# RWKV-7 recurrence on one core: ScalarE's own part of the key placed behind the two copies of the second inverse level

## The chip, the cores and the metric

The kernel runs on one core of a Trainium2 chip. The metric is the device time in microseconds of one launch. Five engines work at the same time, each with its own queue that it takes strictly in order: PE (TensorE, the matrix multiplier), ACT (ScalarE), DVE (VectorE), POOL (GpSimd) and SP, which only starts transfers here. They wait for each other through semaphores, counters that one engine raises and another waits on. PSUM, the memory into which PE writes, has eight banks of 128 x 512 float32 values.

## The reference

A decoder trunk of two layers over 512 tokens of width 1024: one layer with an RWKV-7 time mix, one with dilated attention; both also attend to 256 memory tokens and end in a gated MLP. The change lies in the time mix:

```python
p = h @ a_w_in                      # r, k, v and three small inner projections
xs = p + (prev - p) * mu            # token shift: prev is p one token earlier
kk = heads(k * k_k);  kk = kk / max(norm(kk), 1e-12)
k = k * (1 + (a - 1) * k_a)
def step(S, inp):                   # for each of 12 heads, token after token
    sa = einsum('bhvk,bhk->bhv', S, -kk_t)
    S = S * w_t + sa * (kk_t * a_t) + v_t * k_t
    return S, einsum('bhvk,bhk->bhv', S, r_t)
```

The token shift splits into p * (1 - mu), called the own part below, and the neighbour's part, prev * mu.

## The kernel before

The kernel keeps features on the 128 partitions and tokens along the free dimension. The twelve heads are worked on as six pairs, so that a pair of 64 features each fills the 128 partitions. The 512 tokens are cut into eight chunks of 64, and inside a chunk the token after token update is replaced by a triangular system whose inverse is built by doubling, in five levels v = 0 to 4.

**The pipeline over pairs.** `step(j, front, back, post)` is written out for each engine and for j = 0 to 7, without a loop on the chip. In step j an engine does the front of pair j (projections r, k, v, decay, token shift), the back of pair j - 1 (inverse and state) and the post part of pair j - 2 (norm of the output y). All three are there for j = 2 to 5. Step 1 has no post part, step 0 neither back nor post, step 6 no front.

**One level of the inverse.** PE multiplies (`inverse_y`, 32 small matmuls into two banks, semaphore `cx_mm` once per bank), ACT copies each bank to SBUF (its own `inverse_y`, two copies of 128 x 256, semaphore `y1_sb`), PE multiplies again (`inverse_d`, waits for the copies, semaphore `dx_mm`), and DVE adds the product to the inverse and transposes it (`inverse_add`, semaphores `dx_add` and `xt_tr`). The next level's `inverse_y` on PE waits for `dx_add`, its `inverse_d` for `xt_tr`. Behind each level PE does two quarters of the projections of r, k and v (`fill`, six matmuls of 128 x 512 each); their weights are split into a high and a low part by POOL (semaphore `q_split`).

**The key.** When PE has done quarter 3 (semaphore `krv_mm`, between level 0 and level 1), ACT may write the own part of the key into `kx` (`own_part`, L1380, semaphore `own`). DVE then adds the neighbour's part (`shifted`, L1772, waits for `own`, raises `shifted`). On ACT follow `kkr` (L1433, waits for `shifted`) and its square (L1437, semaphore `kk_sq`); POOL (`bb`, L2253) waits for `kkr`. In DVE's queue `shifted` stands directly ahead of `inverse_add(j, 1)`. PE's quarter 8 writes the key's bank again and so waits for `shifted`.

**Nothing is scheduled by a planner.** The order on each engine is the order in which the code is written. Most of the recurrence's tiles are views of one SBUF tensor, `arena`, which is why the profile names so many operands `arena`. L1222 is the helper `copy`, L1219 the helper `root` (square root), L543 the helper that issues every matmul.

Of the kernel before, what the change touches and what calls it, by code (L numbers as in the profile page):

```python
# [132 lines left out]
def trunk(nc, xT, memT, consts, params, ropes, masks, w_small, w_mem, w_pairs, w_ring, outT):  # L133
    ctx = ExitStack()
    with ctx:
# [5 lines left out]
        def sem(name):  # L141
            if name not in made:
                made[name] = ctx.enter_context(nc.semaphore(name))
            return made[name]
# [199 lines left out]
        def flat(a):  # L344
            return a.rearrange("p a b -> p (a b)")
# [871 lines left out]
        def _(act):  # L1217
            def root(out, in_, count, eps):
                return nc.scalar.activation(out, in_, ACT.Sqrt, bias=eps, scale=1.0 / count)  # L1219

            def copy(out, in_):
                return nc.scalar.activation(out, in_, ACT.Copy)  # L1222
# [101 lines left out]
            def mem_exps(l, c):  # L1324

                g = RES * l + c
                b = mem_banks[l][0]
                for hh in range(2):
                    act.wait_ge(sem("ma_nb"), 2 * g + hh + 1)
                    if hh == 0 and c >= 2:  # L1330
                        act.wait_ge(sem("ma_tr"), 2 * g - 2)
                    for i in range(2):
                        k = 2 * hh + i
                        nc.scalar.activation(mem_slots(l, c)[:, k, :], bank[b + hh][:, i * NMEM:(i + 1) * NMEM], ACT.Exp,
                                             bias=stat[:, 4 + k:5 + k], scale=mem_scale_at(l, i, c, hh),
                                             accum_out=stat[:, 8 + k:9 + k]).then_inc(sem("ma_exp"), 1)

            def mem_turned_out(l, c):

                g = RES * l + c  # L1340
                b = mem_banks[l][1]
                if c:
                    act.wait_ge(sem("ma_o"), g)
                for t in range(2):
                    act.wait_ge(sem("ma_tr"), 2 * g + t + 1)
                    copy(mem_turned[l][:, t, :, :], bank[b + t][:, :].rearrange("p (h u) -> p h u", u=P)).then_inc(sem("ma_pt"), 1)

            def mem_output(l, c):

                g = RES * l + c  # L1350
                act.wait_ge(sem("ma_o"), g + 1)
                for i in range(2):
                    q = copy(mem_result(l, i, c), bank[mem_banks[l][2]][:, i * P:(i + 1) * P])
                q.then_inc(sem("ma_y"), 1)
# [8 lines left out]
            def inverse_y(j, v):  # L1363
                for hh in range(2):
                    act.wait_ge(sem("cx_mm"), 2 * (LEVELS * j + (v + 1 - LEVELS)) + hh - 1)
                    copy(flat(Y1[:, hh, :, :]), bank[Y_BANKS[hh]][:, hh * CP * CHUNK:(hh + 1) * CP * CHUNK]).then_inc(sem("y1_sb"), 1)
# [12 lines left out]
            def own_part(dst, b, j, k, sig):  # L1379
                nc.scalar.activation(dst, bank[b][:, :], ACT.Identity, scale=dcol(j, k)).then_inc(sem(sig), 1)  # L1380

            def step(j, front, back, post):
# [34 lines left out]
                if post:  # L1417
                    act.wait_ge(sem("y_sum"), 2 * j - 2)
                    root(ysd, ysd, HD, lnx_eps).then_inc(sem("y_sd"), 1)
                if front:  # L1420
                    act.wait_ge(sem("krv_mm"), 3 * j + 1)
                    if back:
                        act.wait_ge(sem("rk"), j)
                    own_part(kx, KRV_BANKS[0], j, MUK, "own")
                    if not back:
                        mem_output(0, 0)
                        mem_turned_out(0, 1)
                        mem_exps(0, 3)
                if back:
                    inverse_y(j, 1)  # L1430
                if front:
                    act.wait_ge(sem("shifted"), 3 * j + 3)
                    nc.scalar.activation(kkr, kx, ACT.Identity, scale=pcol(j, KKP)).then_inc(sem("kkr"), 1)  # L1433
# [76 lines left out]

            act.wait_ge(sem("zeroed"), 1)
            step(0, True, False, False)
            step(1, True, True, False)
            for j in range(2, PAIRS):
                step(j, True, True, True)
# [936 lines left out]
```

## Time and profile before

| | |
|---|---|
| time, median of 3 runs | 1380.22 us (1378.97 to 1380.69) |
| time of the profiled execution | 1376.75 us |
| span of the profiled execution, first to last instruction | 1374.7 us |
| granted clock of TensorE, mean | 0.999 of full |
| PE busy | 1332.9 us, 97% of the span |
| ACT busy | 573.8 us, 42% |
| DVE busy | 761.1 us, 55% |
| POOL busy | 380.0 us, 28% |
| own parts (L1380) | 18, median 684 ns, between 87.6 and 340.8 us |

How to read it: "busy" counts the time in which an engine has an instruction in work. The median of the runs is 3.47 us above the profiled execution; the three runs themselves lie within 1.72 us. Matmuls overlap in the records, so that a row's duration may be longer than the distance to the next row.

### The profile page before, as it was taken

The numbers are of one execution on the slowest core, as the hardware profiler recorded it, in microseconds if no ns is written. First come the engines' busy times: TensorE is split into PE (matmuls) and PEld (weight loads), VectorE is DVE, ScalarE is ACT, GpSimd is POOL, SyncE is SP. The second block draws the span as 40 slices with busy tenths as digits, with TensorE's granted clock in tenths as the row PEclk, the third lists the DMA queues.
The fourth block names the chain that finished last, engine by engine and source line by source line (L and its number), as shares of the span: only waits on it lengthen the run. The fifth ranks groups of instructions, "written<-read, shape, count | busy, mean of one in ns | idle before, by whom it ended". The sixth has DMA issues, their size and how long they took to land.

```text
span 1374.7 us, 24418 instructions
## 1 busy us (share of the span) xinstructions
PE 1332.9 (97%) x9730; PEld 1075.3 (78%) x9730; DVE 761.1 (55%) x1030; ACT 573.8 (42%) x915; POOL 380.0 (28%) x350
## 2 busy tenths in 40 slices
PE   6999999999999999999999999999999999999999
PEld 5877777777657888888888887876778888888887
DVE  3873556555446666436665326365577663366642
ACT  6563435534234444214444434355554441244421
POOL 3458567657442111001110134522021110011100
PEclk9999999999999999999999999999999999999999
DMA  7100111011311333322233233422033332222331
GB/s 310 47 33 18 52 36 51 19 48 39 140 59 66 99 100 115 100 76 92 92 110 111 70 105 109 116 70 92 2 92 93 106 121 94 76 92 93 125 111 38
DMA packets 31909, 117.39 MB, mean 85 GB/s; under 512 B 4048, under 2 KB 5840, under 8 KB 30928
## 3 DMA queue, kind: packets, MB, share of 16 engines
q1 hardware_dynamic: 31824, 116.17, 25.9%
q8 instruction: 64, 1.05, 0.3%
q14 instruction: 21, 0.17, 0.0%
HBM read 110.91 MB, written 2.10 MB: 82 GB/s over the span
## 4 chain that ended last, share of the span: by engine, by line
PE 86%; ACT 3%; DVE 3%; issue 2%; POOL 1%; ACTq 0%; DVEq 0%; POOLq 0%
PE bank L543 84%; PE bank L842 1%; PE bank L1144 1%; DVE b_lo L1733 1%; PE bank L665 0%; ACT arena L1222 0%; ACT L1219 0%; ACT L1412 0%; DVE in_lo L1733 0%; ACT w_hi L1222 0%; PE bank L1066 0%; DVE sm_second L2082 0%; DVE arena L1725 0%; DVE x L1974 0%; ACT arena L1380 0%
## 5 line engine op out<-in xcount | busy, mean ns | idle before, releaser
L543 PE MATMUL bank<-in_hi,w_hi 128*128 128x512 f32 x704 | 274.9, 390 | 0.9 <-DVE in_lo L1733 0.9
L543 PE MATMUL bank<-in_hi,w_lo 128*128 128x512 f32 x704 | 273.9, 389 | 0.0
L543 PE MATMUL bank<-in_lo,w_hi 128*128 128x512 f32 x704 | 273.9, 389 | 0.0
L1222 ACT ACTIVATE w_hi<-ring 128x1024 fp32r<-128x1024 f32 (+1 forms) x144 | 162.3, 1127 | 236.6 <-PE bank L543 236.6
L2300 POOL TENSOR_TENSOR z_raw<-silu,conv 128x512 f32<-128x512 f32 x40 | 51.6, 1289 | 537.8 <-DVE conv L2017 503.4
L1711 DVE TENSOR_TENSOR w_lo<-ring,w_hi 128x1024 fp32r<-128x1024 f32 (+1 forms) x124 | 165.2, 1332 | 61.6 <-ACT w_hi L1222 61.2
L543 PE MATMUL bank<-arena 64*64 64x64 f32 (+4 forms) x4220 | 175.6, 237 | 14.9 <-ACT arena L1222 4.1
L543 PEld LDWEIGHTS bank<-arena 64*64 64x64 f32 (+2 forms) x4220 | 149.3, 136 | 50.6 <-issue 40.5
L543 PEld LDWEIGHTS bank<-in_hi,w_hi 128*128 128x128 f32 x704 | 132.1, 188 | 29.5 <-DVE in_lo L1733 1.4
L543 PEld LDWEIGHTS bank<-in_lo,w_hi 128*128 128x128 f32 x704 | 132.1, 188 | 27.9 <-issue 0.5
L543 PEld LDWEIGHTS bank<-in_hi,w_lo 128*128 128x128 f32 x704 | 132.1, 188 | 27.4
L2017 DVE SCALAR_TENSOR_TENSOR conv<-up_raw,par,conv 128x511 f32<-128x511 f32 (+1 forms) x176 | 131.8, 749 | 18.0 <-DVE conv L2017 9.8
L543 PE MATMUL bank<-z_hi,w_hi 128*128 128x512 f32 x352 | 137.4, 390 | 0.1
L543 PE MATMUL bank<-z_hi,w_lo 128*128 128x512 f32 x352 | 137.0, 389 | 0.0
L543 PE MATMUL bank<-z_lo,w_hi 128*128 128x512 f32 x352 | 137.0, 389 | 0.0
L1974 DVE TENSOR_TENSOR x<-bank,x 128x512 f32<-128x512 f32 x48 | 33.1, 690 | 118.8 <-PE bank L543 118.8
L1222 ACT ACTIVATE arena<-bank 128x256 f32<-128x256 f32 (+1 forms) x114 | 53.2, 476 | 109.1 <-PE bank L543 96.6
L1564 ACT ACTIVATE conv<-up_raw,par 128x512 f32<-128x512 f32 x88 | 71.2, 809 | 41.0 <-DVE up_raw L2009 40.5
L543 PE MATMUL bank<-h_hi,q_hi 128*128 128x512 f32 x176 | 75.1, 427 | 12.6 <-POOL q_lo L2191 12.6
L1711 DVE TENSOR_TENSOR z_lo<-z_raw,z_hi 128x512 f32 (+1 forms) x44 | 30.5, 692 | 97.3 <-ACT z_hi L1222 97.3
L1222 ACT ACTIVATE z_hi<-z_raw 128x512 f32 (+1 forms) x44 | 27.8, 632 | 133.0 <-POOL z_raw L2300 122.2
L2191 POOL TENSOR_TENSOR q_lo<-ring,q_hi 128x256 fp32r<-128x256 f32 x88 | 74.3, 846 | 29.6 <-ACT q_hi L1222 23.8
(235 smaller groups left out, 2098.6 us busy)
## 6 DMA issues: line engine op xcount, KB each, us to landing
ring<-w_ring SPq DMA_DIRECT2D x120, 512.0 KB, 3.5
ring<-w_ring SPq DMA_DIRECT2D x32, 704.0 KB, 4.1
ring<-w_pairs SPq DMA_DIRECT2D x18, 512.0 KB, 3.8
arena<-w_mem SPq DMA_DIRECT2D x2, 2048.0 KB, 20.6
b_turn<-b_raw SPq DMA_DIRECT2D x48, 64.0 KB, 2.0
y<-xT SPq DMA_DIRECT2D x2, 1024.0 KB, 8.1
arena<-w_ring SPq DMA_DIRECT2D x4, 512.0 KB, 4.2
x<-xT SPq DMA_DIRECT2D x1, 2048.0 KB, 9.2
```

Source lines behind the costliest of these rows:

```text
L543: return nc.tensor.matmul(out, lhsT, rhs, start=first, stop=last, skip_group_check=True)
L842: q = nc.tensor.transpose(bank[b][:, c * P:(c + 1) * P], src(c), ident)
L1144: m = nc.tensor.transpose(psum[:, 4:7, :].rearrange("p b t -> p (b t)")[:, at:at + P], sm[n % 3][:, b, q * P:(q + 1) * P], ident)
L1222: return nc.scalar.activation(out, in_, ACT.Copy)
L1564: nc.scalar.activation(conv[:, 2 * b + s, :], up_raw[:, 2 * b + s, :], ACT.Identity, scale=tap(l, tile, 2), bias=tap(l, tile, 3)).then_inc ...
L1711: V.tensor_tensor(dst, src, high.bitcast(F32), ALU.subtract).then_inc(sem(sig), 1)
L1733: V.scalar_tensor_tensor(out=lo[:, k, :], in0=x[:, k, :], scalar=col(gain + k), in1=hi[:, k, :].bitcast(F32), op0=ALU.mult, op1=ALU.subtra ...
L1974: V.tensor_tensor(x[:, m, :], bank[out_bank(e, m)][:, :], x[:, m, :], ALU.add).then_inc(sem("x_up"), 1)
L2017: V.scalar_tensor_tensor(out=c[:, lag:T], in0=u[:, 0:T - lag], scalar=tap(l, 2 * p + (2 * HALF * half + s), 2 - lag), in1=c[:, lag:T], op0 ...
L2191: G.tensor_tensor(q_lo[:, w, :], src, q_hi[:, w, :].bitcast(F32), ALU.subtract).then_inc(sem("q_split"), 1)
L2300: G.tensor_tensor(z_raw[:, b, :], silu[:, b, :], conv[:, 2 * b + 1, :], ALU.mult).then_inc(sem("z_raw"), 1)
```

## The change

Two lines move in the ACT queue's code. In every step with a back part the two copies of level 1 now stand ahead of the key's own part, which was ahead of them. Nothing is added or removed, and no other engine's queue changes.

```diff
                 if post:
                     act.wait_ge(sem("y_sum"), 2 * j - 2)
                     root(ysd, ysd, HD, lnx_eps).then_inc(sem("y_sd"), 1)
+                if back:
+                    inverse_y(j, 1)
                 if front:
                     act.wait_ge(sem("krv_mm"), 3 * j + 1)
                     if back:
                         act.wait_ge(sem("rk"), j)
                     own_part(kx, KRV_BANKS[0], j, MUK, "own")
...
                         mem_output(0, 0)
                         mem_turned_out(0, 1)
                         mem_exps(0, 3)
-                if back:
-                    inverse_y(j, 1)
                 if front:
                     act.wait_ge(sem("shifted"), 3 * j + 3)
                     nc.scalar.activation(kkr, kx, ACT.Identity, scale=pcol(j, KKP)).then_inc(sem("kkr"), 1)
```

The ACT queue in step 1, the only step with front and back but no post. A minus is the kernel before, a plus the changed one; the two copies are `L1222 ... x2`, the own part of the key is L1380, `kkr` L1433 and its square L1437.

```order
 L1413 ACTIVATE arena<-arena 128x520
 L1222 ACTIVATE arena<-bank 128x8x64 [waits w1_mm]
+L1222 ACTIVATE arena<-bank 128x256 [waits cx_mm] x2
 L1380 ACTIVATE arena<-bank,derived 128x512 [waits rk,krv_mm]
-L1222 ACTIVATE arena<-bank 128x256 [waits cx_mm] x2
 L1433 ACTIVATE arena<-arena,par 128x512 [waits shifted]
 L1437 ACTIVATE arena<-arena 128x512 [waits kkss_mm,kkr]
```

The own part moved behind two copies that wait for PE's product of level 1, and behind it there is still `kkr`.

The same queue in step 2; steps 3, 4 and 5 read alike. L1219 is the square root of the post part with the load of its table ahead of it.

```order
 L1219 ACT_TABLE_LOAD
 L1219 ACTIVATE arena<-arena,epsb 128x8 [waits y_sum]
+L1222 ACTIVATE arena<-bank 128x256 [waits cx_mm] x2
 L1380 ACTIVATE arena<-bank,derived 128x512 [waits rk,krv_mm]
-L1222 ACTIVATE arena<-bank 128x256 [waits cx_mm] x2
 L1433 ACTIVATE arena<-arena,par 128x512 [waits shifted]
 L1437 ACTIVATE arena<-arena 128x512 [waits kkss_mm,kkr]
```

Here the copies moved up to the square root, and what stood between them is now behind them.

DVE's queue in step 2, the same rows in both kernels: the shift L1772 waits for `own`, and the addition L1828 and the transpose L1832 of level 1 stand behind it.

```order
L1867 RECIPROCAL arena<-arena 128x8 [waits y_sd]
L1869 TENSOR_TENSOR arena<-arena 128x512 [waits y_rc]
L1772 SCALAR_TENSOR_TENSOR arena<-bank,par,arena 128x511 [waits own]
L1828 TENSOR_TENSOR arena<-bank,arena 128x64x4 [waits dx_mm]
L1832 STREAM_TRANSPOSE arena<-arena 128x512 [waits dx_add]
L1883 TENSOR_TENSOR arena<-arena 128x512 [waits shifted,kkr,fa]
```

Nothing moved here; what moved is the time at which `own` is raised for the third row.

## Rows read from the trace of the kernel before

**Rows 1.** Page, the chain that ended last: shares of the span by engine

```profile
PE 86%; ACT 3%; DVE 3%; issue 2%; POOL 1%; ACTq 0%; DVEq 0%; POOLq 0%
```

**Rows 2.** The chain that ended last, in step 2: start us, duration us, what

```profile
173.25 0.30 ACT arena L1219
173.55 0.57 ACT arena L1380
174.12 0.28 ACT arena L1222
174.40 0.14 issue
```

**Rows 3.** Timeline, PE: start us, us, instruction, [idle before <-releaser]

```profile
172.56 1.15 PE L543 MATMUL bank<-arena 64*64 64x64 f32 x32
174.54 1.12 PE L543 MATMUL bank<-arena 64*64 64x32 f32 x32 [0.83 <-ACT arena L1222]
...
178.99 2.38 PE L543 MATMUL bank<-arena 64*64 64x64 f32 x64
...
317.73 1.12 PE L543 MATMUL bank<-arena 64*64 64x32 f32 x32 [0.83 <-ACT arena L1222]
```

**Rows 4.** Timeline, ACT, step 2, from the own part on

```profile
173.45 0.67 ACT L1380 ACTIVATE arena<-bank,derived 128x512 f32<-128x512 f32 x1
174.02 0.65 ACT L1222 ACTIVATE arena<-bank 128x256 f32<-128x256 f32 x2
176.01 0.73 ACT L1433 ACTIVATE arena<-arena,par 128x512 f32<-128x512 f32 x1 [1.34 <-DVE arena L1772]
...
179.72 0.85 ACT L1222 ACTIVATE arena<-bank 128x256 f32<-128x256 f32 x2 [2.32 <-PE bank L543]
180.47 0.77 ACT L1445 ACTIVATE arena<-bank,par 128x512 f32<-128x512 f32 x1
```

**Rows 5.** Timeline, DVE, step 2: what stands around the shift L1772

```profile
173.82 1.50 DVE L1869 TENSOR_TENSOR arena<-arena 128x512 f32<-128x512 f32 x1
175.24 0.74 DVE L1772 SCALAR_TENSOR_TENSOR arena<-bank,par,arena 128x511 f32<-128x511 f32 x1
175.90 0.41 DVE L1828 TENSOR_TENSOR arena<-bank,arena 128x256 f32<-128x256 f32 x1
176.34 0.71 DVE L1832 STREAM_TRANSPOSE arena<-arena 128x512 f32<-128x512 f32 x1
```

**Rows 6.** Timeline, step 1: PE, ACT and DVE around the same place

```profile
125.24 2.38 PE L543 MATMUL bank<-arena 64*64 64x64 f32 x64
...
130.53 2.38 PE L543 MATMUL bank<-arena 64*64 64x64 f32 x64
...
125.34 0.69 ACT L1380 ACTIVATE arena<-bank,derived 128x512 f32<-128x512 f32 x1 [0.72 <-PE bank L543]
125.97 0.85 ACT L1222 ACTIVATE arena<-bank 128x256 f32<-128x256 f32 x2
...
131.26 0.85 ACT L1222 ACTIVATE arena<-bank 128x256 f32<-128x256 f32 x2 [3.03 <-PE bank L543]
...
126.06 0.75 DVE L1772 SCALAR_TENSOR_TENSOR arena<-bank,par,arena 128x511 f32<-128x511 f32 x1 [2.48 <-ACT arena L1380]
127.65 0.42 DVE L1828 TENSOR_TENSOR arena<-bank,arena 128x256 f32<-128x256 f32 x1 [0.84 <-PE bank L543]
```

**Rows 7.** Timeline, POOL, step 2: a split, a mask, a later split

```profile
172.82 0.72 POOL L2191 TENSOR_TENSOR q_lo<-ring,q_hi 128x256 fp32r<-128x256 f32 x1
173.50 1.26 POOL L2227 TENSOR_TENSOR arena<-arena,cst 128x512 f32<-128x512 f32 x1
...
178.96 0.73 POOL L2191 TENSOR_TENSOR q_lo<-ring,q_hi 128x256 fp32r<-128x256 f32 x1
```

**Rows 8.** Timeline, PE, late in steps 1 and 2: idle that nothing released

```profile
155.69 1.09 PE L543 MATMUL bank<-arena 64*64 64x64 f32 x30 [0.91 <-issue]
...
203.46 1.96 PE L543 MATMUL bank<-arena 64*64 64x64 f32 x60 [1.15 <-issue]
```

## The prediction, written before the changed kernel ran

> **What bounds the kernel now.** I read the page's chain first [rows 1]: 86% of the span goes through PE, so a microsecond counts only where PE stands still. Then the chain of the recurrence in order of time [rows 2]. In step 2 it leaves PE and runs through ACT: the square root at 173.25 us, the own part of the key for 0.57 us, the first of the two copies of level 1, then PE again after 0.14 us of issue. So the moved instruction itself lies on the path that sets the end. Third, PE's timeline [rows 3] says what this costs: the 32 matmuls of `inverse_y(2, 1)` start at 172.56 and end at 173.71, the 32 of `inverse_d(2, 1)` start at 174.54, with 0.83 us of idle that an ACT copy ended. The same gap stands in steps 3, 4 and 5 (the last one at 317.73, again 0.83): four gaps in all. Fourth, the two neighbours of the moved instruction, ACT and DVE [rows 4, 5], and last the same place in step 1 [rows 6], which looks different.
>
> **The copies in steps 2 to 5.** No work is added or removed; only start times move. Before, the own part starts at 173.45 and the first copy at 174.02, so the own part takes 0.57 us of ACT's queue (it is 0.67 long, and the next instruction starts before it ends) [rows 4]. After, the first copy takes the place at 173.45, if PE's product is there. Is it? Where the copy does wait for PE, at level 2, it starts at 179.72, 0.73 us after PE began that level at 178.99 [rows 3, 4]; in step 1 the distance is again 0.73 (125.24 to 125.97) [rows 6]. For level 1 of step 2 this makes 172.56 + 0.73 = 173.29, earlier than 173.45. So the copy isn't held and PE starts 0.57 us sooner, at 173.97, with 0.26 us of idle left. Bounds for this term: ACT might start the copy only when the square root has ended (173.25 + 0.30 = 173.55 [rows 2]), a gain of 0.47; it cannot start it before the product is ready, at 173.29, a gain of 0.73. I take 0.57, because the own part does follow the square root at that distance now.
>
> The second copy waits for the second bank, which is complete when the 32 matmuls end, at 173.71. It is no new wait for PE, whose first 16 matmuls of `inverse_d` fill about 0.56 us (half of 1.12 [rows 3]) and so last to 174.53, while the copy is over at about 174.14, if it takes what is left of the pair of 0.85 us after its first 0.42 [rows 4].
>
> At this place I hold the trace against a rule. The chain has the own part at 0.57 us [rows 2]. The Trainium skill (ScalarE: Activation LUTs, What ACT_TABLE_LOAD costs) gives an ACTIVATE 186 ns plus 0.833 ns per element, about 93 ns more per pointer operand, and an overlap of 93 ns with its neighbour; for 512 elements and one pointer this is an estimate of 706 - 93 = 613 ns, by which the sum below would be 2.45 us. The trace has the row, and I use the row.
>
> **The own part after its move.** It is issued behind the second copy. At level 2 the instruction behind a pair of waiting copies starts 0.75 us after the first of them (179.72 to 180.47) [rows 4], that is about 1.48 us after PE began the level. So in step 2 it starts at 172.56 + 1.48 = 174.04 instead of 173.45, 0.6 us late. DVE's shift can start 0.72 us after an own part starts (125.34 to 126.06 [rows 6]), so at 174.76. But DVE is occupied until 175.24 by L1869 of the post part, 1.50 us long [rows 5]: 0.48 us of cover. The shift, the addition of level 1 at 175.90, the transpose, and `kkr` at 176.01 keep their times. If L1869 did not cover it, the addition would be up to about 0.6 us late, and that too would be hidden, see next.
>
> **Does the gain live on behind the gap?** PE now reaches level 2 at 178.99 - 0.57 = 178.42. It needs the addition of level 1 (175.90 + 0.41 = 176.31 [rows 5]): 2.1 us of slack. From POOL it needs the mask, done at 174.76, and the splits: that of quarter 5 not before `inverse_d` of level 1 ends (174.54 + 1.12 - 0.57 = 175.09; done at 173.54), that of quarter 7 not before level 2 ends (178.42 + 2.38 = 180.80; done at 179.69) [rows 3, 7]: 1.1 us of slack or more, as these are the earliest moments. ACT's copies of level 2 waited 2.32 us for PE [rows 4], so they move with PE, and `yln` (L1445) and what follows on DVE with them. Nothing that stays in place is in the way, so each step should hand on 0.57 us. The later ring transfers are started by semaphores that PE raises and move too. From the last step to the end PE carries the chain [rows 1].
>
> **Step 1.** There is no post part, ACT is free early, and the copies start at 125.97, exactly when PE's product allows [rows 6]; the 64 matmuls of the level take 2.38 us without a gap of the kind above. Moving the own part behind them gains nothing. It starts at 125.24 + 1.48 = 126.72 instead of 125.34, 1.38 us late. The shift starts at 127.44 and delays the addition from 127.65 to 127.44 + 0.66 = 128.10 (0.66 is the distance of the two in [rows 5]). PE wants it at 130.53: 2.0 us of slack are left after the addition's 0.42. `kkr` and its square end some 2 us after the shift begins, near 129.6, ahead of ACT's next copies at 131.26 [rows 6]. Cost: nothing, hidden by PE's quarters 4 and 5. Step 6 has no own part, so nothing changes there.
>
> **The sum.** 4 x 0.57 = 2.28 us less, with bounds 4 x 0.47 = 1.9 and 4 x 0.73 = 2.9. The span of the profiled execution goes from 1374.7 to 1372.4, its time from 1376.75 to 1374.5. The median of the runs stands 3.47 above that execution; taken off the median, 1380.22 - 2.28 gives 1377.9 us, or 0.17% less. A difference of 0.2%, here 2.76 us, is about what a measurement of this kernel can tell from no change, so the likeliest outcome lies just inside "the same".
>
> **Rivals.**
>
> *The gain is a little larger, beyond 0.2%.* Two ways. The copies start as early as the product allows, the upper bound, 2.9 us: 1377.3. Or the 0.57 us also moves PE out of one of its stalls: late in steps 1 and 2 it stands idle for 0.91 and 1.15 us for which no semaphore is named [rows 8], while the same code in steps 3 and 4 runs without. If one of 1.15 goes, 2.28 + 1.15 = 3.4: 1376.8. Against it: nothing in the profile ties the stalls to these times. The Trainium skill (Runtime: NRT & Kernel Launch, Instruction fetch mechanics) has instruction fetch run ahead of the engine, mostly hidden; if these stalls are fetches, rows 8 speak against "hidden", and no row here names their cause.
>
> *The gain is lost again.* The same stalls work the other way: if PE arrives sooner only to wait longer for whatever stalls it, up to 0.57 us is lost in each of the steps that have a stall, or a new one of 1.15 us comes up. One new stall leaves 1.1 us of gain, 1379.1; two leave nothing, 1380.2. For it: steps 1 and 2 have such stalls and steps 3 and 4, with the same code, have none, so they aren't fixed by the code alone.
>
> *The move does nothing.* If the square root, and not the own part, held the copies, or if the second copy set PE's restart, the gap would stay: 1380.2. Against it is the chain, which names the own part with 0.57 us.
>
> *Slower.* The shift now sits behind two copies that wait for PE, and DVE's addition of level 1 sits behind the shift, so that a loop closes: PE, ACT, DVE, PE. It decides only when the addition ends later than 178.42 in steps 2 to 5, or than 130.53 in step 1. That takes a further delay of 2.1 us on top of the 0.48 of cover, or 2.0 in step 1; each microsecond beyond is paid up to five times. With 1.0 us beyond the slack in all five steps it costs 5.0, less the 2.28 gained: 2.7 us, 1382.9, the point at which it would read as slower; with 2.0 us it would be 1387.9. I see no row that long between own part and addition.
>
> **How the numbers follow.** Forecast, 1.9 to 2.7 us gained: 0.55. Larger gain, past 2.76: 0.27. Lost wholly or in part, and no effect: 0.13. Slower by over 0.2%: 0.05. So faster 0.27, within 0.2% 0.68, slower 0.05. The range runs from 1376.1 (upper bound of the gap and one stall of 1.15 gone: 1380.22 - 2.92 - 1.15) to 1380.4, where nothing is gained, rounded up for the runs' scatter; what it leaves out is the slower case and some scatter.
>
> **What would show it.** In the changed trace PE's idle before `inverse_d(j, 1)` in steps 2 to 5 falls from 0.83 to about 0.26 us; the copies follow the square root by 0.20 us; the own part starts about 0.6 us later there and 1.4 us later in step 1; DVE's addition of level 1 keeps its place against the square root; in step 1 it is 0.45 us later, and PE's level 2 doesn't move against level 1. The distance from one step to the next shrinks by 0.57 us, apart from the stalls. I am wrong if the idle shrinks and the steps don't, if PE waits for DVE at level 2, or if the copies start later than 0.3 us behind the square root.

## The result and the profile after

| | before | changed |
|---|---|---|
| median of 20 runs | 1378.57 us (1374.27 to 1380.69) | 1375.0 us (1373.35 to 1379.44) |
| ratio | | 0.9982, 95% interval 0.9974 to 0.9990 |
| profiled execution: time, span | 1376.75, 1374.7 us | 1375.58, 1373.5 us |
| TensorE's mean granted clock in it | 0.999 | 0.999 |

The change makes the kernel 0.18% faster, 2.5 us, where 0.17% was forecast. The absolute time was missed all the same: 1375.0 lies 2.9 us below the forecast of 1377.9 and 1.1 below the range. The base was wrong, not the mechanism. The before column shows it: over 20 runs the old kernel's median is 1378.57 us, not the 1380.22 of the first three. The 2.5 us come from the ratio, which needn't be that of the two medians; these lie 3.6 us apart.

First the chain of the changed kernel in step 2, in the form of [rows 2]. L1380 is gone from it; the copy follows the square root directly.

```profile
174.33 0.30 ACT arena L1219
174.63 0.28 ACT arena L1222
174.91 0.14 issue
```

PE's timeline, to be held against [rows 3]:

```profile
173.64 1.15 PE L543 MATMUL bank<-arena 64*64 64x64 f32 x32
175.04 1.12 PE L543 MATMUL bank<-arena 64*64 64x32 f32 x32 [0.26 <-ACT arena L1222]
...
179.48 2.38 PE L543 MATMUL bank<-arena 64*64 64x64 f32 x64
...
316.56 1.12 PE L543 MATMUL bank<-arena 64*64 64x32 f32 x32 [0.26 <-ACT arena L1222]
```

The idle before the second product of level 1 is 0.26 us in all four steps, where it was 0.83 (0.84 in step 3). Level 2 starts 5.84 us after level 1 began (179.48 - 173.64), before it was 6.43. ACT and DVE in the same step, to be held against [rows 4, 5]:

```profile
174.53 0.68 ACT L1222 ACTIVATE arena<-bank 128x256 f32<-128x256 f32 x2
175.11 0.68 ACT L1380 ACTIVATE arena<-bank,derived 128x512 f32<-128x512 f32 x1
177.09 0.72 ACT L1433 ACTIVATE arena<-arena,par 128x512 f32<-128x512 f32 x1 [1.29 <-DVE arena L1772]
...
174.90 1.49 DVE L1869 TENSOR_TENSOR arena<-arena 128x512 f32<-128x512 f32 x1
176.31 0.74 DVE L1772 SCALAR_TENSOR_TENSOR arena<-bank,par,arena 128x511 f32<-128x511 f32 x1
176.97 0.41 DVE L1828 TENSOR_TENSOR arena<-bank,arena 128x256 f32<-128x256 f32 x1
```

Counted from the square root, the copies start after 0.20 us, the own part after 0.78 (before 0.20), the shift after 1.98 (before 1.99) and `kkr` after 2.76 (before 2.76): the long multiplication L1869 covers the later own part. Step 1, against [rows 6]:

```profile
126.87 2.38 PE L543 MATMUL bank<-arena 64*64 64x64 f32 x64
132.13 2.38 PE L543 MATMUL bank<-arena 64*64 64x64 f32 x64
...
128.35 0.68 ACT L1380 ACTIVATE arena<-bank,derived 128x512 f32<-128x512 f32 x1
...
129.06 0.75 DVE L1772 SCALAR_TENSOR_TENSOR arena<-bank,par,arena 128x511 f32<-128x511 f32 x1 [3.85 <-ACT arena L1380]
129.73 0.41 DVE L1828 TENSOR_TENSOR arena<-bank,arena 128x256 f32<-128x256 f32 x1
```

Counted from the start of level 1 the own part is 1.38 us later (1.48 against 0.10) and the addition 0.45 (2.86 against 2.41), but level 2 follows after 5.26 us, before 5.29. The late stalls of PE, against [rows 8]:

```profile
156.74 1.09 PE L543 MATMUL bank<-arena 64*64 64x64 f32 x30 [0.39 <-issue]
...
204.03 1.96 PE L543 MATMUL bank<-arena 64*64 64x64 f32 x60 [1.27 <-issue]
```

They are still there, of another length. To see the gain without them I measure from the last own part of step 0 (L1380) to the square root of step 7 (L1219) and take off the idle marked "issue" in steps 1, 2 and 5: before 400.00 - 108.05 - 2.30 = 289.65 us, after 398.77 - 109.67 - 1.92 = 287.18. That is 2.47 us less, 0.62 a step. The span of the profiled execution fell by only 1.2 us, and not by the 2.3 forecast: with its stalls this stretch is 2.85 us shorter (291.95 against 289.10), but it began 1.62 us later (109.67 against 108.05), behind work that the change doesn't touch.

### The profile page after: what moved, and what is told of

Same layout as the page of the kernel before. It is cut to its first block, busy times and chain, and to the rows that moved or that the text cites. A ratio compares the mean times of both kernels' runs of the same rounds, so it can differ in the third digit from the quotient of the medians.

```text
span 1373.5 us, 24418 instructions
## 1 busy us (share of the span) xinstructions
PE 1333.5 (97%) x9730; PEld 1076.0 (78%) x9730; DVE 762.6 (56%) x1030; ACT 574.1 (42%) x915; POOL 380.7 (28%) x350
## 4 chain that ended last, share of the span: by engine, by line
PE 86%; ACT 3%; DVE 3%; issue 2%; POOL 1%; ACTq 0%; DVEq 0%; POOLq 0%
PE bank L543 84%; PE bank L842 1%; PE bank L1144 1%; DVE b_lo L1733 1%; PE bank L665 0%; ACT arena L1222 0%; ACT L1219 0%; ACT L1412 0%; DVE in_lo L1733 0%; ACT w_hi L1222 0%; PE bank L1066 0%; DVE sm_second L2082 0%; DVE arena L1725 0%; DVE x L1974 0%; PE bank L852 0%
## 5 line engine op out<-in xcount | busy, mean ns | idle before, releaser
L1222 ACT ACTIVATE w_hi<-ring 128x1024 fp32r<-128x1024 f32 (+1 forms) x144 | 162.2, 1126 | 236.6 <-PE bank L543 236.6
L1222 ACT ACTIVATE arena<-bank 128x256 f32<-128x256 f32 (+1 forms) x114 | 53.4, 476 | 106.6 <-PE bank L543 94.2
L1222 ACT ACTIVATE z_hi<-z_raw 128x512 f32 (+1 forms) x44 | 27.8, 633 | 132.9 <-POOL z_raw L2300 122.1
```

## Experiments

Twelve runs follow, two of them repeats, each against runs of the kernel before on the same chip. "That stretch" is the one just defined, stalls taken off.

**The base.** The kernel before, unchanged.

> The kernel before, unchanged, timed as if it were a change. It measures the base and the scatter, on which the forecast's absolute time and range rested. If the forecast missed because it started from a median of three runs that was high by chance, this median lies nearer 1378.6 us (20 runs) than 1380.2 (three runs), single runs scatter over some 5 us, and the ratio is 1.000 within 0.001. If the base is 1380.2 and the later runs were the exception, it comes out near 1380.

Measured: 1377.71 us median of 12 runs (1374.85 to 1380.70), beside 1377.22 of 27; ratio 0.9999 (0.9989 to 1.0009). That stretch took 289.53 us. So 1380.22 was a high draw. Much of the difference from run to run goes with TensorE's clock. Two 5 us windows of the unchanged kernel in that execution; the columns are the length of the window, the busy time of PE, PEld, DVE, ACT and POOL, the granted clock of TensorE, the DMA's share and its GB/s:

```profile
800.00:805.00 5.00, 5.00 (x31) 4.46 (x31) 0.91 (x5) 2.54 (x4) 2.36 (x1) 0.84 0.21 52
805.00:810.00 5.00, 5.00 (x20) 4.03 (x19) 0.00 (x0) 1.63 (x3) 0.00 (x0) 0.81 0.22 88
```

The same windows of the changed kernel, in an execution (`change_again`, below) with a mean clock of 1.000:

```profile
800.00:805.00 5.00, 5.00 (x24) 4.17 (x25) 0.54 (x3) 1.29 (x4) 0.41 (x1) 1.00 0.35 105
805.00:810.00 5.00, 5.00 (x28) 4.25 (x27) 1.46 (x3) 1.24 (x3) 2.38 (x1) 1.00 0.14 29
```

In the unchanged kernel's execution the clock falls from 2.4 to 1.2 GHz for part of the time: 5 x 0.16 + 5 x 0.19 = 1.75 us lost. No idle stands ahead of this fall, as PE is busy all 5.00 us; the execution with the full clock does the same work there. The execution with `w1_copy_behind` (below) has such a fall in two other places, each behind an idle of PE that every kernel has (1.79 and 2.64 us, ended by DVE):

```profile
850.00:860.00 10.00, 9.91 (x42) 8.10 (x43) 5.50 (x14) 2.54 (x5) 3.60 (x2) 0.83 0.45 129
950.00:960.00 10.00, 9.98 (x90) 7.67 (x92) 8.60 (x19) 6.45 (x13) 0.00 (x0) 0.83 0.00 0
```

All 91 runs of the old kernel for which the mean clock is known, on three chips, and the 31 of the change, sorted by it (median us, number of runs):

| mean granted clock | 1.000 | 0.999 | 0.998 | 0.996 |
|---|---|---|---|---|
| before | 1375.5 (10) | 1376.7 (22) | 1378.3 (53) | 1380.0 (6) |
| changed | 1372.6 (2) | 1374.3 (9) | 1375.0 (12) | 1378.1 (7) |

(One more run of the change had 0.997 and 1375.1 us.) From a full clock to 0.996 the time grows by 4.5 and 5.5 us, beside a range of 6.7 us of all 91 runs. The clock isn't the whole of it: the 53 runs at 0.998 alone lie between 1375.7 and 1380.7. At equal clock the change is 2.9, 2.4, 3.3 and 1.9 us faster.

**Which steps gain.** The copies go ahead of the own part in step 1 alone, or in steps 2 to 5 alone. The cut below has the first; the second swaps the two conditions. (In step 6, which has no own part, the place makes no difference.)

```diff
-                if back:
+                if back and not post:
+                    inverse_y(j, 1)
                 if front:
...
-                if back:
+                if back and not (not post):
                     inverse_y(j, 1)
```

> The copies stand ahead of the own part in step 1 alone, in steps 2 to 5 behind it as before. Theory (only the steps with a square root gain): no gain, ratio 1.000; PE's idle before the level 1 product stays 0.83 us in steps 2 to 5, the own part of step 1 starts about 1.4 us later. Rival (the gain comes from every step alike): a fifth of the 2.5 us gained, 0.5 us, and a gap that changes in step 1.

Measured: ratio 1.0003 (0.9995 to 1.0012), idle 0.84 us in steps 2 to 5, that stretch 289.49 us: no gain and no cost. The interval alone would still allow the rival's 0.5 us; the unchanged idle and stretch don't.

> The copies stand ahead of the own part in steps 2 to 5 alone. Theory: the whole gain, ratio 0.998, idle 0.26 us four times, and step 1 as in the kernel before. Rival (step 1 contributes or costs): a ratio that differs from the full change's by 0.5 us or more, and a step 1 that is longer or shorter by that than in the full change.

Measured: ratio 0.9966 (0.9953 to 0.9979), better than expected by 2 us, although that stretch took 287.08 us, within 0.1 of the full change. It had only five runs, and their mean clocks were 1.000 four times and 0.999. I repeated it beside the change.

> The change itself once more, beside the next one on the same chip. Theory: ratio 0.9982 within 0.001, and within it runs of a full mean clock lie near 1373 us and those of 0.998 near 1375, so that the clock sets most of the scatter.

> The move in steps 2 to 5 alone once more. It came out at 0.9966, 2 us better than the whole change, in five runs with a mean clock of 0.999 to 1.000. Theory (that was the clock in 800 to 960 us, not the step 1): with more runs the ratio is that of the change beside it within 0.001, and at equal clock the two agree within 0.5 us. Rival (the move costs some 2 us in step 1): the ratio stays near 0.9966 and is 2 us better at equal clock.

Measured: the change 0.9985 (0.9973 to 0.9996), steps 2 to 5 alone 0.9977 (0.9968 to 0.9985), medians 1374.27 and 1374.18 us; that stretch 287.09 and 287.14. The runs of the change at full clock lie at 1372.6 us and those at 0.998 at 1374.2, near the 1373 and 1375 expected. At equal clock, all runs of each kernel pooled, steps 2 to 5 alone lie at 1372.7, 1373.4 and 1374.6 us for 1.000, 0.999 and 0.998, the change at 1372.6, 1374.3 and 1375.0. So in the recurrence the two are the same, and the 2 us went with the clock. The expected 0.5 us at equal clock was missed at 0.999 (0.9 us), with five and nine runs; I take it for scatter, but that isn't settled.

**What stands ahead of the copies is paid.** The old order, with one, two or three more instructions like the own part ahead of it, which write to a new tile `spare`:

```diff
                     if back:
                         act.wait_ge(sem("rk"), j)
+                    for i in range(3 if back else 0):
+                        nc.scalar.activation(spare[:, i, :], bank[KRV_BANKS[0]][:, :], ACT.Identity, scale=dcol(j, MUK))
                     own_part(kx, KRV_BANKS[0], j, MUK, "own")
```

> The old order with three more instructions like the own part (0.57 us each in ACT's queue) right ahead of it in steps 1 to 5; they write to a spare tile and their results are not used. Theory (the copies are paid by what stands ahead of them): PE's idle grows from 0.83 to 0.83 + 1.71 = 2.54 us in steps 2 to 5 and to about 1.7 in step 1; the sum is 4 x 1.71 + 1.65 = 8.5 us more, ratio 1.006. Rival (PE's quarters and the other engines absorb most of it, and the 2.5 us gained came from elsewhere): under 3 us more.

Measured: ratio 1.0115 (1.0100 to 1.0130), 15.9 us (14.4 by the medians, the figure that the next expectation uses), where 8.5 were expected. The idle came out as worked out: 2.57, 2.57, 2.58 and 2.58 us, and 1.80 in step 1. PE's timeline in step 4:

```profile
280.28 1.12 PE L544 MATMUL bank<-arena 64*64 64x32 f32 x32 [2.58 <-ACT arena L1223]
...
282.25 0.63 PE L544 MATMUL bank<-h_hi,q_lo 128*128 128x512 f32 x1
282.68 0.63 PE L544 MATMUL bank<-h_hi,q_hi 128*128 128x512 f32 x1
...
285.31 0.39 PE L544 MATMUL bank<-h_lo,q_hi 128*128 128x512 f32 x1
285.54 0.39 PE L544 MATMUL bank<-h_hi,q_lo 128*128 128x512 f32 x1
...
330.82 1.12 PE L544 MATMUL bank<-arena 64*64 64x32 f32 x32 [2.58 <-ACT arena L1223]
```

The windows around the same place, with the granted clock as the third column from the right:

```profile
275.00:280.00 5.00, 2.70 (x40) 2.02 (x38) 1.80 (x3) 4.97 (x9) 4.84 (x7) 1.00 0.00 0
280.00:285.00 5.00, 4.72 (x41) 3.94 (x42) 2.35 (x4) 1.76 (x4) 2.49 (x4) 0.66 0.01 3
285.00:290.00 5.00, 4.89 (x79) 4.13 (x78) 1.39 (x2) 1.44 (x3) 4.79 (x5) 1.00 0.00 0
```

After the idle the matmuls start 0.43 us apart and then again 0.23: the granted clock fell to 1.2 GHz and rose again, 5 x 0.34 = 1.7 us lost in this window. On the path it cost 1.5: from this product to that of step 5 it takes 50.54 us (280.28 to 330.82), before it took 47.29 (270.44 to 317.73), and 1.75 of the 3.25 more are idle. The same happened in steps 2, 3 and 5, which makes some 6 us beside 8.8 of idle and so the 14.5 us between the two profiled executions (1391.21 against 1376.75). The sum of 8.5 left the clock out.

> The old order with one more instruction like the own part ahead of it in steps 1 to 5, to a spare tile, its result not used. PE's idle should be 1.40 us in steps 2 to 5 and about 0.6 in step 1, 2.9 us more in all. Theory (a longer idle costs its length as long as TensorE's clock stays at its upper level, and three more cost 14.4 us instead of 8.6 because the clock fell after idles of 2.6 us): granted clock 1.00 from 110 to 400 us, ratio 1.002. Rival (the excess of the three is a cost of each added instruction, 5.8 / 3 = 1.9 us each): 4.8 us more, ratio 1.0035, with a full clock.

Measured: ratio 1.0021 (1.0011 to 1.0031), 2.9 us, idle 1.42 us four times. The rival's 1.0035 lies outside the interval. But a full clock was expected and wasn't kept: in step 3 it fell after 1.42 us of idle, in step 4 it did not. The windows of these two steps:

```profile
220.00:230.00 10.00, 8.58 (x87) 6.77 (x86) 4.61 (x7) 5.84 (x11) 9.14 (x12) 0.83 0.01 2
...
270.00:280.00 10.00, 8.47 (x135) 6.97 (x133) 4.42 (x6) 6.19 (x13) 9.70 (x12) 1.00 0.01 2
```

> The same with two more instructions, results not used; idle 1.97 us in steps 2 to 5 and about 1.2 in step 1, 5.7 us more by idle alone. Theory: ratio 1.004 plus 1.8 us for each step after whose idle the granted clock falls, which the windows of the trace must show; with none 1.004, with four 1.0095. Rival (cost by added instruction): 9.6 us, ratio 1.007, with a full clock.

Measured: ratio 1.0073 (1.0053 to 1.0093), idle 1.99 to 2.00 us. In the profiled execution the clock fell after the idle of step 3 alone, to 0.83 in both 10 us windows there: a fall twice as long, 3.4 us. The two theories can't be told apart by the ratio; the granted clocks of the six runs speak against the rival, which needs 9.6 us more with a full clock: 1383.2 us at 0.998, 1386.2 at 0.995, 1388.7 at 0.994, 1392.7 at 0.990. Those at 0.998 are 4.9 us above the old kernel's at that clock (1378.3), half of the rival's price.

**How far the loop is from closing.** The new order with three or seven such instructions between the copies and the own part. The fourth to seventh write over rows of `spare` again and each waits for an earlier one of them, on a semaphore of their own; the own part still came 3.98 us later, as expected.

> The new order with the same three instructions ahead of the own part, behind the copies; results not used. The own part is 1.71 us later. Theory (0.48 us of cover by DVE's long multiplication and 2.1 us of slack before PE's level 2, 2.0 in step 1): addition of level 1 is 1.2 us later, PE never waits for it, the gain of the change stays, ratio about 0.998. Rival (the loop PE, ACT, DVE, PE is already nearly closed): PE waits for DVE before level 2, and the gain is lost.

Measured: ratio 0.9985 (0.9976 to 0.9994), the gain is kept; that stretch took 287.15 us. The addition of level 1 in step 4, and PE's level 2:

```profile
272.02 0.41 DVE L1831 TENSOR_TENSOR arena<-bank,arena 128x256 f32<-128x256 f32 x1
...
273.29 2.38 PE L544 MATMUL bank<-arena 64*64 64x64 f32 x64
```

The addition ends at 272.43, 0.86 us ahead of PE. By the prediction's slack, 2.1 - (1.71 - 0.48) = 0.87.

> The new order with seven such instructions, 3.99 us later own part; results not used. Theory (the loop closes past 2.6 us in steps 2 to 5 and past 2.0 in step 1): PE waits about 1.4 us before level 2 in steps 2 to 5 and about 2.0 in step 1, together 7.6 us more than the change, ratio to before about 1.004. Rival (slack is larger than the rows said, or PE's later waits absorb it): ratio below 1.000.

Measured: ratio 1.0094 (1.0076 to 1.0112), 15.4 us more than the change instead of 7.6. PE's waits before level 2 of steps 1 and 5:

```profile
132.71 1.15 PE L544 MATMUL bank<-arena 64*64 64x64 f32 x32 [2.14 <-DVE arena L1833]
...
336.19 1.15 PE L544 MATMUL bank<-arena 64*64 64x64 f32 x32 [1.54 <-DVE arena L1833]
```

They are 2.14 and four times 1.53 or 1.54, as worked out from the slack (2.0 and 1.4). The rest goes with the clock again, which fell in steps 1, 2 and 3 but not in 4 and 5, to 0.71 and 0.77 in the two 10 us windows at the wait of step 1: 10 x 0.29 + 10 x 0.23 = 5.2 us.

**Better orders.** Two ways to take the 0.26 us that are left. First the copy of W1, which stood ahead of the square root's table load, goes behind the level's copies:

```diff
-                if back:
-                    act.wait_ge(sem("w1_mm"), j)
-                    copy(WA[:, :, :, 0, :], ...).then_inc(sem("w1_sb"), 1)
...
                 if back:
                     inverse_y(j, 1)
+                    act.wait_ge(sem("w1_mm"), j)
+                    copy(WA[:, :, :, 0, :], ...).then_inc(sem("w1_sb"), 1)
```

> On top of the change the copy of W1 (128x512, ahead of the square root's table load) goes behind the two copies of level 1, ahead of the own part. Theory (ACT's queue still holds the copies for the 0.26 us that is left): idle falls to about 0.10 us, as the product is ready 0.16 us before the copies start now; 4 x 0.16 = 0.6 us less than the change, ratio about 0.9977 to before. Rival (PE's product sets the copies by now): nothing more. Rival of the slower side (the own part, 0.6 us later again, makes DVE's shift and level 2 late): PE waits for DVE at level 2; by theory the shift is at most 0.1 us later and hidden by 2 us.

Measured: ratio 0.9976 (0.9965 to 0.9987). In the chain of step 4 PE now runs on with only the hand-over of 0.11 us between its products:

```profile
262.06 5.14 PE bank L543 x76
267.20 0.11 issue
267.31 4.07 PE bank L543 x44
```

That stretch took 286.62 us, 0.5 to 0.6 less than the change, nearly the 0.6 expected. The intervals of the two ratios overlap, so the time alone doesn't tell them apart.

Second, the square root and its table load go behind the copies instead:

```diff
-                if post:
-                    act.wait_ge(sem("y_sum"), 2 * j - 2)
-                    root(ysd, ysd, HD, lnx_eps).then_inc(sem("y_sd"), 1)
                 if back:
                     inverse_y(j, 1)
+                if post:
+                    act.wait_ge(sem("y_sum"), 2 * j - 2)
+                    root(ysd, ysd, HD, lnx_eps).then_inc(sem("y_sd"), 1)
```

> On top of the change the square root of the post part and its table load go behind the copies. Theory: the copies start as soon as the product is ready, idle about 0.10 us, a gain of 0.16 us a step; but the square root ends 2.2 us later, so DVE's multiplication, the shift and the addition of level 1 are about 2.2 us later, at 178.5 on the scale of the old step 2, where PE wants it at 178.3: about 0.2 us lost a step. Together as the change, within 0.5 us. Rival (the table load is hidden, no cost at all): 0.6 us less than the change. Rival (the loop closes hard, as the yn rows are also late for PE's transposes): over 2 us more than the change.

Measured: ratio 0.9984 (0.9975 to 0.9994), but that stretch is 286.59 us, 0.6 less than the change (287.18 and 287.09): the first rival by the trace, while the time doesn't tell it from the theory. The loss of 0.2 us a step didn't come, because DVE was quicker than before. DVE, POOL and PE in step 4:

```profile
270.83 0.70 DVE L1869 TENSOR_TENSOR arena<-arena 128x512 f32<-128x512 f32 x1
...
272.11 0.41 DVE L1828 TENSOR_TENSOR arena<-bank,arena 128x256 f32<-128x256 f32 x1
...
270.94 1.75 POOL L2227 TENSOR_TENSOR arena<-arena,cst 128x512 f32<-128x512 f32 x1
...
273.07 2.38 PE L543 MATMUL bank<-arena 64*64 64x64 f32 x64
```

L1869 took 0.70 us instead of 1.49, so the addition ended at 272.52, 0.55 ahead of PE. With the old 1.49 it would have ended 0.24 behind, as expected.

## Why the prediction was right and where it was wrong

- **The moved instruction lies on the path, four times.** Right: idle 0.83 to 0.26 in steps 2 to 5, nothing in step 1 alone, all of it in steps 2 to 5 alone.
- **0.57 us a gap, 2.28 in all.** Right in kind, slightly small: 0.62 a step, 2.4 to 2.5 in all by the traces, by the ratios 2.5 (1.4 to 3.6) and 2.1 (0.6 to 3.7). The idle itself shrank by 0.57 or 0.58. That 0.18% came out where 0.17% was forecast is closer than the interval (0.10% to 0.26%) can vouch for.
- **The own part is covered.** Right, 0.78 us after the square root as against 0.20, and the shift unmoved. The slack of 2.6 us behind it was right to 0.15: three more instructions left 0.86 us, seven closed the loop by 1.54 (expected 1.4).
- **Step 1 costs nothing.** Right, 1.38 and 0.45 us later as worked out.
- **The rivals.** The stalls did come out otherwise (0.39 and 1.27 instead of 0.91 and 1.15), but they do in every execution: in seven executions of kernels that share the code around it, the one of step 1 was 0.23 to 1.02 us. "If one of 1.15 goes" had no ground in the change. A gain past 2.76 us is inside the interval of the ratio; the trace's 2.47 speaks against it.
- **The step that failed** is "taken off the median, 1380.22 - 2.28 gives 1377.9 us", and the range with it. It took a median of three runs for the kernel's time and let only the gain vary, with scatter allowed at the top end alone. The sign was on the page: the profiled execution, the same program, had 1376.75, 3.47 us less, more than the whole gain. Of the 2.9 us by which 1377.9 was high, 1.65 are the base (1380.22 against 1378.57). With the base right and the gain unchanged the forecast would have been 1376.3, and the measured time would still be 1.3 lower. Of these 1.3 us 0.2 are the gain (2.5 by the ratio, not 2.28); the rest is the scatter of the medians, which lie 3.6 us apart. How the runs of the two kernels were shared out over the clock levels may be behind it, but that isn't shown, as the clocks of those 20 old runs are not known. The old kernel's own runs go from 1374 to 1381 us; less the gain, the lower end of the range had to be near 1372.
- **The price of "slower"** was too low. "Each microsecond beyond is paid up to five times" left out the clock: the loop closed by 1.5 to 2.1 us cost 15.4, where the waits themselves add up to 8.3.

## What to carry to other kernels

In an in-order queue on the critical chain, what stands ahead of the instruction that another engine waits for is paid in full, at the distance to the next start (0.57 us), not at its duration (0.67), until the next producer is the last one. Before moving something back, count the cover and slack it has on its new path; rows of one trace gave them here to 0.15 us. Put a small gain to a ratio, not to a median of three runs, and ask first what the kernel's own runs scatter by.

## What the runs showed of the hardware

**An idle PE can cost more than its length.** A fall to 1.2 GHz mostly costs 1.5 to 1.8 us, but 3.4 behind the idle of 1.99 us, as much at 950 us in `copies_ahead_of_root`, and 5.2 behind the idle of 2.14. Beside the copies of level 1 it followed an idle of 0.83 us in none of four steps, of 1.42 in one of four, of 2.0 in one of four, of 1.80 not in the one there was, and of 2.57 in all four; before level 2 an idle of 1.54 in two of four and of 2.14 in the one there was (each in one profiled execution). So it is not fixed by the idle's length alone, and what else decides was not tried. The Trainium skill (TensorE: Matmul & The Clock Gate, HAM oscillation — how this bites in real kernels) describes waits for a transfer between bursts of matmuls that bring the lower clock back at every repeat; the four of four after 2.57 us agree, though here it is ScalarE that PE waits for, and the idles of 1.42 to 2.0 us show repeats that are spared. Such falls also come at some of three places between 800 and 960 us, two behind an idle and one, at 803 us, behind none. The mean clock that they lower goes with 4.5 of the 6.7 us by which the unchanged kernel's runs differ.

**DVE and POOL slow each other, and the order decides which.** In the old step 2 POOL's L2227 began at 173.50 and took 1.26 us, and DVE's L1869, begun at 173.82 [rows 5, 7], took 1.50. With L1869 first (270.83) it took 0.70 and L2227 (270.94) 1.75. It is alike in steps 2 to 5 of each: 1.49 to 1.51 us for L1869 in both kernels, where POOL is first, 0.69 to 0.77 in `copies_ahead_of_root` and `w1_copy_behind`, where DVE is. The Trainium skill (SBUF — State Buffer, Who interferes with whom) has a DVE instruction with two inputs in SBUF contend with a GpSimd instruction that reads SBUF, and the order of issue decide who is held up; both rows agree.
